# Another order of loads, splits and zero products ahead of the first matrix product of a streaming encoder

**Profile.** How to read it: one execution, slowest core, us unless ns; L and a number is a source line. 1 busy time by engine, 2 the same in 40 slices (tenths; PEclk the granted TensorE clock), 3 DMA queues, 4 the chain that set the end, 5 groups by cost and what they waited for, 6 DMA issues and landing times.

```text
span 1519.1 us, 26213 instructions
## 1 busy us (share of the span) xinstructions
PE 1499.9 (99%) x10288; PEld 1411.8 (93%) x10288; DVE 963.6 (63%) x1660; ACT 608.1 (40%) x1113; POOL 403.7 (27%) x452
## 2 busy tenths in 40 slices
PE   9999999999999999999999999999999999999997
PEld 6889967999999999999988998689999999999997
DVE  3323677589895279973323257757898933899633
ACT  4322177236453135552232322862455521455420
POOL 3280020443231002222305500305342210122233
PEclk9999999999999999999999999999999999999998
DMA  5321254223233224312233212632333332342222
GB/s 209 119 76 56 84 186 185 75 82 138 102 139 109 71 84 140 112 58 82 74 104 124 85 43 98 229 127 75 111 112 135 109 113 74 102 142 91 69 90 70
DMA packets 44459, 162.59 MB, mean 107 GB/s; under 512 B 5792, under 2 KB 8256, under 8 KB 43264
## 3 DMA queue, kind: packets, MB, share of 16 engines
q1 hardware_dynamic: 39680, 129.70, 26.2%
q0 software_dynamic: 2464, 28.26, 4.9%
q10 hardware_dynamic: 2208, 3.15, 0.6%
HBM read 149.08 MB, written 30.88 MB: 118 GB/s over the span
## 4 chain that ended last, share of the span: by engine, by line
PE 79%; DVE 13%; issue 3%; ACT 3%; DMA 0%; POOL 0%; DVEq 0%; POOLq 0%; ACTq 0%; SPq 0%
PE PSUM L2114 27%; PE PSUM L2490 22%; PE PSUM L2164 14%; PE PSUM L2189 6%; PE PSUM L2562 5%; PE PSUM L2090 3%; DVE WL L1784 2%; DVE SUM L1777 1%; DVE XN L1789 1%; ACT PS L1017 1%; DVE CT L1836 1%; DVE YL L1846 1%; DVE EXL L1784 1%; DVE RS L1366 1%; DVE WL L1361 1%
## 5 line engine op out<-in xcount | busy, mean ns | idle before, releaser
L1361 DVE TENSOR_TENSOR WL<-RAW,WH 128x1024 fp32r<-128x1024 f32 (+1 forms) x126 | 159.0, 1263 | 281.9 <-ACT WH L963 281.9
L963 ACT ACTIVATE WH<-RAW 128x1024 fp32r<-128x1024 f32 (+1 forms) x126 | 118.1, 939 | 418.9 <-PE PSUM L2114 263.5
L2490 PE MATMUL PSUM<-XNH,WH 128*128 128x320 f32 x536 | 166.8, 311 | 0.5 <-DVE WL L1784 0.5
L2490 PE MATMUL PSUM<-XNH,WL 128*128 128x320 f32 x536 | 165.5, 309 | 0.0
L2490 PE MATMUL PSUM<-XNL,WH 128*128 128x320 f32 x536 | 165.5, 309 | 0.0
L890 POOL COPY TAIL<-GP 128x2 f32 x44 | 27.2, 618 | 390.0 <-DVE GP L1883 346.4
L2114 PE MATMUL PSUM<-XNH,WH 128*128 128x320 f32 x560 | 129.3, 312 | 1.6 <-DVE XNL L1731 1.6
L2114 PE MATMUL PSUM<-XNH,WL 128*128 128x320 f32 x560 | 127.5, 308 | 0.0
L2114 PE MATMUL PSUM<-XNL,WH 128*128 128x320 f32 x560 | 127.5, 309 | 0.0
L2164 PE MATMUL PSUM<-WH,XNH 128*128 128x512 f32 (+1 forms) x320 | 122.4, 382 | 0.6 <-DVE WL L1361 0.6
L2164 PE MATMUL PSUM<-WL,XNH 128*128 128x512 f32 (+1 forms) x320 | 121.8, 381 | 0.0
(11 more groups left out here) (337 smaller groups left out, 3954.3 us busy)
## 6 DMA issues: line engine op xcount, KB each, us to landing
RAW<-w_gu SPq DMA_DIRECT2D x88, 512.0 KB, 4.1
RAW<-w_in SPq DMA_DIRECT2D x40, 512.0 KB, 3.7
RAW<-w_down SPq DMA_DIRECT2D x32, 384.0 KB, 3.0
RAW<-w_down SPq DMA_DIRECT2D x32, 320.0 KB, 2.9
CAK<-ca_kt SPq DMA_DIRECT2D x16, 512.0 KB, 4.8
CAV<-ca_v SPq DMA_DIRECT2D x16, 512.0 KB, 4.8
RAW<-w_out SPq DMA_DIRECT2D x16, 512.0 KB, 3.7
ca_kt_copy<-ca_kt POOLq DMA_DIRECT2D x16, 512.0 KB, 5.1
```

Source lines behind the costliest of these rows:

```text
L963: nc.scalar.activation(WH[:, s, 0:width], RAW[:, s, 0:width], ACT.Copy).then_inc(hi_ready[s], 1)
L1361: nc.vector.tensor_tensor(WL[:, s, 0:width], RAW[:, s, 0:width], WH[:, s, 0:width].bitcast(F32), ALU.subtract).then_inc(lo_ready[s], 1)
L2490: last = nc.tensor.matmul(out, w[:, P * k:P * (k + 1)], x, start=start and k == 0 and p == 0, stop=stop and k == KT // 2 - 1 and p == 2)
```

**Timings so far.**

| | before |
|---|---|
| median of 3 runs | 1522.55 us (1521.81 to 1523.56) |
| profiled execution: time, span | 1520.7 us, 1519.1 us |
| TensorE matmul busy | 1499.9 us (99%) |
| VectorE, ScalarE, GpSimd busy | 963.6 (63%), 608.1 (40%), 403.7 us (27%) |
| mean granted TensorE clock | 0.997 |
| weight load of a zero product at 4.54 us | 0.34 us |
| TensorE's waits in the first 120 us | 1.8 us for the zeros, 0.6 us for WL |

**Reference program.**

```python
def reference(x_prompt, x_sample, ...):
    hp, hs = x_prompt, x_sample
    for l in range(DEPTH):                                  # DEPTH = 2
        mp, ... = mixer_prompt(rms_norm(hp, norm_mix[l]), w_in[l], ...)
        hp = hp + mp @ w_out[l]
        fp, cvp = conv_ffn(rms_norm(hp, norm_ffn[l]), zero_conv, w_gate[l], w_up[l], ...)
        hp = hp + fp
...
def mixer_prompt(hn, w_in, sinks, rel_table):
    qa, ka, va, ga, qb, kb, vb, qc, kc, vc = split_proj(hn @ w_in)
```

**Patch.** SyncE loads unit 0 as two halves with signals of their own, then unit 1, then frame tiles 4 to 7; ScalarE's queue carries tiles 0 to 3. High and low parts of unit 0 are made half by half, those of frame tile 0 in a part of 256 columns and one of 384, and TensorE waits for each part where it needs it. The first frame parts and squares of layer 0 wait for their own tile's load and no longer for SyncE's count of tiles in order (`residual`). The squares of tiles 0 to 2 go behind the high parts of tiles 2 and 3. The wait of the fifth block for all frames is left out in layer 0. There are three zero products in place of six.

```diff
-        SP_X, ACT_X = (2, 3, 5, 7), (1, 4, 6)
+        SP_X, ACT_X = (4, 5, 6, 7), (1, 2, 3)
...
+        HEAD_FRAMES, HEAD_WIDTH = slice(0, HALF_PROMPT), GROUP_WIDTH[0]
...
-            load_unit(0, 0, w_in[0, 0])
+            sp.dma_start(RAW[:, 0, 0:HEAD_WIDTH], w_in[0, 0, :, 0:HEAD_WIDTH]).then_inc(head_raw, 16)
+            sp.dma_start(RAW[:, 0, HEAD_WIDTH:], w_in[0, 0, :, HEAD_WIDTH:]).then_inc(raw_loaded[0], 16)
+            load_unit(0, 1, w_in[0, 1])
             for k in SP_X:
                 sp.dma_start(X[:, k, :], x_in[:, k, :]).then_inc(x_loaded[k], 16)
-            load_unit(0, 1, w_in[0, 1])
...
-                    act.wait_ge(residual, first_residual + k + 1 - KT)
+                    if l == 0 and name == "mix":
+                        act.wait_ge(x_loaded[k], 16)
+                    else:
+                        act.wait_ge(residual, first_residual + k + 1 - KT)
...
-                    act.wait_ge(residual, k + 1)
+                    act.wait_ge(x_loaded[k], 16)
                     nc.scalar.activation(F[:, k, :], X[:, k, :], ACT.Square).then_inc(head_square, 1)
 
+            act.wait_ge(head_raw, 16)
+            nc.scalar.activation(WH[:, 0, 0:HEAD_WIDTH], RAW[:, 0, 0:HEAD_WIDTH], ACT.Copy).then_inc(head_hi, 1)
             act.wait_ge(gain_loaded, 16)
-            norm_hi(0, "mix", 0, KT, [0])
-            hi(0, 0)
+            act.wait_ge(x_loaded[0], 16)
+            gain = GAIN[:, 0, 0, 0:1]
+            nc.scalar.activation(XNH[:, 0, HEAD_FRAMES], X[:, 0, HEAD_FRAMES], ACT.Copy, scale=gain).then_inc(head_frames_hi, 1)
+            normed_hi.done(nc.scalar.activation(XNH[:, 0, HEAD_FRAMES.stop:], X[:, 0, HEAD_FRAMES.stop:], ACT.Copy, scale=gain),
+                           ("mix", 0))
+            act.wait_ge(raw_loaded[0], 16)
+            nc.scalar.activation(WH[:, 0, HEAD_WIDTH:], RAW[:, 0, HEAD_WIDTH:], ACT.Copy).then_inc(hi_ready[0], 1)
             norm_hi(0, "mix", 0, KT, [1])
-            head_squares(range(3))
             hi(0, 1)
             norm_hi(0, "mix", 0, KT, range(2, 4))
+            head_squares(range(3))
...
-            norm_lo(0, "mix", 0, KT, [0])
-            lo(0, 0)
+            dve.wait_ge(head_hi, 1)
+            nc.vector.tensor_tensor(WL[:, 0, 0:HEAD_WIDTH], RAW[:, 0, 0:HEAD_WIDTH], WH[:, 0, 0:HEAD_WIDTH].bitcast(F32),
+                                    ALU.subtract).then_inc(head_lo, 1)
+            dve.wait_ge(x_loaded[0], 16)
+            dve.wait_ge(head_frames_hi, 1)
+            nc.vector.scalar_tensor_tensor(out=XNL[:, 0, HEAD_FRAMES], in0=X[:, 0, HEAD_FRAMES], scalar=GAIN[:, 0, 0, 0:1],
+                                           in1=XNH[:, 0, HEAD_FRAMES].bitcast(F32), op0=ALU.mult, op1=ALU.subtract)\
+                .then_inc(head_frames_lo, 1)
...
-                    if b == SAMPLE:
+                    if l and b == SAMPLE:
...
-                pe.wait_ge(lo_ready[s], CREDIT + unit_use(l, n) + 1)
+                if l == 0 and n == 0:
+                    pe.wait_ge(head_lo, 1)
+                else:
+                    pe.wait_ge(lo_ready[s], CREDIT + unit_use(l, n) + 1)
...
+                    if l == 0 and n == 0 and k == 1:
+                        pe.wait_ge(lo_ready[s], CREDIT + unit_use(l, n) + 1)
+                    if l == 0 and n == 0 and k == 0:
+                        pe.wait_ge(head_frames_lo, 1)
+                    elif ready:
...
+                        if l == 0 and n == 0 and k == 0 and b == 2:
+                            ready(k)
...
-            for _ in range(6):
+            for _ in range(3):
                 nc.tensor.matmul(PSUM[:, 6, :], MS[:, 0, :], MS[:, 0:4, :].rearrange("p a n -> p (a n)"), start=True, stop=True)
```

More of the change, by code:

```diff
@@ L278, in build @@
         column_sums = signal("column_sums", NORMS)
+        head_raw, head_hi, head_lo = sem("head_raw"), sem("head_hi"), sem("head_lo")
+        head_frames_hi, head_frames_lo = sem("head_frames_hi"), sem("head_frames_lo")
+        HEAD_FRAMES, HEAD_WIDTH = slice(0, HALF_PROMPT), GROUP_WIDTH[0]
         head_zeros, head_square, head_added = sem("head_zeros"), sem("head_square"), sem("head_added")
@@ L1371, in norm_lo @@
                     xh, xl = norm_tile(name, k)
-                    dve.wait_ge(residual, first_residual + k + 1 - KT)
+                    if l == 0 and name == "mix":
+                        dve.wait_ge(x_loaded[k], 16)
+                    else:
+                        dve.wait_ge(residual, first_residual + k + 1 - KT)
                     normed_hi.wait(dve, l, (name, k))
@@ L1689, in _ @@
             dve.wait_ge(gain_loaded, 16)
-            norm_lo(0, "mix", 0, KT, [0])
-            lo(0, 0)
+            dve.wait_ge(head_hi, 1)
[6 more added lines that the diff above has]
+                .then_inc(head_frames_lo, 1)
+            normed_hi.wait(dve, 0, ("mix", 0))
+            normed_lo.done(nc.vector.scalar_tensor_tensor(out=XNL[:, 0, HEAD_FRAMES.stop:], in0=X[:, 0, HEAD_FRAMES.stop:],
+                                                          scalar=GAIN[:, 0, 0, 0:1],
+                                                          in1=XNH[:, 0, HEAD_FRAMES.stop:].bitcast(F32),
+                                                          op0=ALU.mult, op1=ALU.subtract), ("mix", 0))
+            dve.wait_ge(hi_ready[0], 1)
+            nc.vector.tensor_tensor(WL[:, 0, HEAD_WIDTH:], RAW[:, 0, HEAD_WIDTH:], WH[:, 0, HEAD_WIDTH:].bitcast(F32),
+                                    ALU.subtract).then_inc(lo_ready[0], 1)
             norm_lo(0, "mix", 0, KT, [1])
@@ L2152, in token_products @@
                 s = n % 2
-                pe.wait_ge(lo_ready[s], CREDIT + unit_use(l, n) + 1)
+                if l == 0 and n == 0:
+                    pe.wait_ge(head_lo, 1)
+                else:
+                    pe.wait_ge(lo_ready[s], CREDIT + unit_use(l, n) + 1)
                 for k2 in range(SLABS):
                     k = SLABS * kk + k2
-                    if ready:
+                    if l == 0 and n == 0 and k == 1:
[3 more added lines that the diff above has]
+                    elif ready:
                         ready(k)
```

**Effect.** New time over old: 1.0019, so close to no change.

The kernel with the change takes 1524.51 us (median of 20 runs, 1521.38 to 1526.85), the kernel before 1521.33 us beside it (20 runs, 1520.45 to 1523.56). The ratio is 1.0019, 95% interval 1.0013 to 1.0025: 3.2 us slower, where 2.07 us faster was forecast; 1524.51 us lies above the stated range, which ended at 1522.8 us.

What follows compares the result with a forecast made beforehand. Behind the first ten microseconds TensorE was taken as the bound (99% of the span busy). The first product's earlier start, 9.49 - 7.42 = 2.07 us, gave 1522.55 - 2.07 = 1520.5 us, range 1518.9 to 1522.8 us.

Steps and rivals of the forecast that it cites:

- the first product would start near 7.42 us, 2.07 us sooner: Chain into the first product: 6.40 + 0.42 + 0.13 + 0.42 + 0.05 gives 7.42 us against 9.49 us, 2.07 us gained.
- The two steps on 256 columns: High and low part of frame tile 0's first 256 columns, before the first product: 0.42 us each.
- the rest of the first frame tile and the second weight half would be covered by the products already started: First two blocks: six products, about 1.4 us, cover the rest of the tile; the second weight half has 3.5 us.
- the sum of squares would be ready 0.9 us ahead of TensorE: Sum ready at 31.21 us, TensorE asks at 34.26 us; 2.1 us less leaves 0.9 us.
- nothing gives the gain back: Behind the first product TensorE is the bound, so the 2.07 us gained should mostly stay until the end.
- The strongest way to the other side: TensorE idle 6.3 to 7.4 us, half-speed products some 8 us, costing 4 us: 1524.5 us; slower by over 0.2% 0.07.

**Why the prediction was wrong.**

The main cause: weight unit 2, the third of the `w_in` units, reaches TensorE too late. In the changed kernel it is asked for at 13.68 us, lands at 22.55 us, and its low part is done at 24.90 us, while TensorE has finished unit 1 at 21.7 us and stands still for 3.2 us. That is more than the 2.02 us that the earlier start gained. Asking for unit 2 right behind the frames, with nothing else changed, took the wait away and turned 3.2 us slower into 1.95 us faster than the kernel before (1519.67 against 1521.62 us).

- That the first product would start near 7.42 us, 2.07 us sooner, came out: 7.47 us, 2.02 us sooner. Two small errors cancelled. The two steps on 256 columns took 0.51 and 0.48 us where 0.42 us each was estimated, but the frame tile was taken up at 6.22 us and not at 6.40 us.
- That the rest of the first frame tile and the second weight half would be covered by the products already started was right: there is no wait between 7.47 and 21.7 us.
- That the sum of squares would be ready 0.9 us ahead of TensorE held only because TensorE came late. It ended at 31.83 us, not earlier than before (31.21 us) but later, and with unit 2 on time TensorE waited 0.5 us for it.
- That nothing gives the gain back was the step that failed: the loads behind the first ones were taken as covered, at no cost. The prediction looked at weight unit 1, the second, which does come sooner, and not at unit 2. Unit 1 comes sooner because it goes ahead of frames 4 to 7; these land last in its place, at 13.2 us in place of about 11.5 us. SyncE asks for ST (the retention state, 768 KB, first used near 177 us in the kernel before) and then for unit 2 only behind a wait for all frames, so this gate moved from 11.55 to 13.30 us.
- The gate is not the whole delay. From its request to its landing unit 2 took 6.07 us before (11.93 to 18.0 us) and 8.87 us in the change, so of the 4.55 us by which it landed later 1.75 us are the later request and 2.80 us the longer way. An estimate from these rows gives the wait: with the 2.35 us that its high and low part took behind the landing in the change, unit 2 would have been ready 3.4 us ahead of need before (20.35 against 23.76 us); the need came 2.05 us sooner (21.71 us), the request 1.75 us later and the way was 2.80 us longer, which leaves -3.2 us.
- Either of two edits takes the wait away in the profile. With unit 2 ahead of ST, or with ST and unit 2 asked for without the wait for all frames, unit 2 landed at 18.7 and 16.5 us and TensorE did not wait for it; the medians were 0.60 and 0.86 us below before, within the noise.
- Why the way was longer is shown in part. In the change SyncE's queue moved nothing from 13 to 15 us and 0.06, 0.20, 0.27 and 0.32 MB in the four microseconds behind that; before it moved 0.11, 0.29, 0.36 and 0.40 MB from 12 to 16 us. The 150 and 399 GB/s that the chip moved from 13 to 15 us went to the 724 KB of constants on ScalarE's queue. ScalarE had asked for these at 11.94 us, ahead of ST; before, it was held up by unit 1 and asked at 12.67 us, behind ST and unit 2. With the constants moved far back unit 2 was still 7.76 us under way, so they account for about 1.1 us, and the cause of the rest stays open.
- The strongest way to the other side was named as TensorE idle between the zero products and the first product, the clock lost, 1524.5 us. The time came out right (1524.51 us) by luck, for another reason. In the profile of the change the 1.0 us of idle there cost no clock; the clock fell behind the 3.2 us wait for unit 2, from 26 to 29.4 us (granted clock 0.50, products 0.43 us apart), and cost 1.68 us. But the named way does exist: with only one zero product, TensorE idle for 3.1 us, the products ran 0.43 us apart from 7.04 to 12.3 us, and the first 105 took 27.26 in place of 24.77 us. That is 5.3 us of slow clock and a cost of 2.5 us, where 8 and 4 us were assumed without a row that gives them. And in two profiled executions in which frame tile 0 landed late, 2.5 and 2.7 us of idle brought the granted clock, averaged over stretches of 2 to 4 us, down to between 0.50 and 0.81.

In sum, for the profiled pair at the column sums (the step behind the first 105 products): -2.02 (start) + 3.23 (wait) + 1.68 (clock) = 2.89 of the 2.99 us measured. In a second profile of the change the wait was 3.6 us, the clock stayed up, and the column sums came 1.45 us late. So the wait is in both profiles, and how often the clock falls with it is the part of the +3.2 us that no single profile gives.

**What to carry to other kernels.**

When an engine is to start earlier, follow its supplies further than the first item: the gain lasts only as far as the first load that did not move with it, and a load behind a gate ("all frames are here") moves with the slowest thing that the gate counts, and what overtakes it on another queue can make its way longer. Reordering loads does not make the sum of bytes smaller; whatever is moved to the front puts something else last, so look who waits for that. Asking for the next weight tile as soon as its buffer is free, ahead of the gate and of data that is needed much later, turned the same change from 3.2 us slower into 1.95 us faster. With the squares spread over ScalarE's gaps as well it was 2.24 us faster, a difference within the noise.

**What the runs showed of the hardware.**

- A clock fall is a matter of the single execution. The same kernel, profiled twice, stood still for 3.2 us and for 3.6 us at the same place, and the clock fell behind the first alone. A wait of 0.9 us (six zero products in the change) brought no fall. The Trainium skill, "TensorE: Matmul & The Clock Gate" (what's actually happening), states that the hardware's watch on TensorE's activity runs freely and does not restart with a kernel; the two profiles agree with that, but no run here shows the watch itself.
- Times and clock falls go together from execution to execution. The 33 runs of the kernel before in one comparison group by their mean granted clock: at 0.998 a median of 1520.47 us (10 runs), at 0.997 1521.66 us (18), at 0.996 1524.20 us (5). One place where falls occur is near 1000 us, where TensorE has four short waits of 0.3 to 0.6 us for ScalarE and VectorE; these windows are of the kernel with unit 2 asked for ahead of ST and of the wait for all frames:

```profile
1000.00:1004.00 4.00, 3.39 (x33) 3.02 (x35) 3.83 (x8) 3.30 (x13) 0.00 (x0) 0.71 0.16 45
1004.00:1008.00 4.00, 4.00 (x32) 2.90 (x29) 0.98 (x2) 1.97 (x7) 0.00 (x0) 0.86 0.63 221
```

  In the profile of before the same stretch reads 1.00. So a span from one profile says little about 2 us: this execution ended at 1519.1 us, as that of before did, though its head was 1.63 us shorter and its median is 1.95 us lower.
- The clock column does not show every slow stretch. In the first microseconds of the kernel with one zero product (unit 2 asked for early) it reads 1.00 while products start 0.43 us apart, as they do where it reads 0.50 later on. The distance between products is the safer sign.
- The time at which the zero products get faster differs between executions of kernels that begin alike: six took 7.10 us in the profile of before and 8.24, 8.07 and 6.87 us in three others; four took 6.42 us, three 4.26 to 5.49 us.
- The same two loads on one queue, ST and behind it unit 2, can take very different times from the request for unit 2 to its landing. Where ScalarE asked for its constants after them it was 6.07 us (the kernel before) and 5.56 us (the change with the old order of loads); where it asked for them first, 8.87 and 9.05 us (the change, profiled twice), 8.79 us (with six zero products) and 7.70 us (the kernel before with the new order of loads). With the constants moved far back it was 7.76 us, so the order of the two queues is not all of it.
- Frame tile 0, second on ScalarE's queue, was taken up by ScalarE at 5.79 to 6.34 us in the profiles of ten kernels and executions whose loads ahead of it are the same, and at 7.32 us (old order of loads) and 7.86 us (constants later) in two more. What delays it stays open.
